# Expert gate and up weights in 1 MB transfers of 8 KB runs, with the gathered activations at a column distance of four

## The chip, the cores and the metric

One core of one Trainium2 chip runs the whole program in one launch. The metric is the device time of that launch in microseconds; lower is better. Three runs of the kernel before gave a median of 1222.58 us (1222.43 to 1223.75).

## The reference, cut to what matters

A layer of a bidirectional encoder on 256 tokens of 2048 columns, all in float32: a combined input projection, a long convolution and a gated unit, an output projection, and then the part that this change touches, a mixture of 16 experts in 4 groups of 4. A token belongs to one group and, in it, to two experts.

```python
p_grp = softmax(h @ w_rg + b_rg);  grp = argmax(p_grp)          # one group of experts a token
top_v, top_i = top_k(le[grp], 2)                                 # two experts in it
act = silu(einsum('bsd,edf->bsef', h, w_gate)) * einsum('bsd,edf->bsef', h, w_up)
x   = x + einsum('bsef,efd->bsd', act * comb[..., None], w_down) # w_gate, w_up: 16 x 2048 x 512
```

The sum over `d`, the 2048 rows of `w_gate` and `w_up`, may be taken in any order, if the columns of `h` are paired with the same rows.

## The kernel before

**Units.** All weights come in units of 1024 floats on 128 partitions (512 KB): two blocks of 128 rows of the weight by 512 columns. A unit passes four engines. SyncE's queue (SP) issues its load. ScalarE (ACT) rounds it to a high part in TensorE's fast float32 format (`w_hi`, `w_more`, `w_hi_last`; L485). VectorE (DVE) subtracts to get the low part (L886). TensorE (PE) multiplies the activations by both (L1968, L1970, L1973 for gate and up; L2038, L2040, L2043 for down). The hi and lo parts lie in a ring of six.

**Slots.** In the expert part the loads go into 16 slots, 0 to 7 in `raw` and 8 to 15 in `raw_more`. Unit `u` of a group goes to slot `u % 16`. Its load is issued when unit `u-16` has been split by VectorE, or, if that is a whole unit (below), when TensorE is through with it. SP takes the loads in order, so one that waits holds all behind it.

**Groups.** The expert part makes four passes, one for a group of experts, in an order found at run time for passes 1 to 3 (pass 0 is group 0). A pass has 96 units: gate and up of expert 0 (units 0 to 15), gate and up of expert 1 (16 to 31), down of expert 0 (32 to 39), gate and up of expert 2 (40 to 55), down of expert 1, gate and up of expert 3 (64 to 79), down of expert 2 (80 to 87) and down of expert 3 (88 to 95). Passes 0 and 2 are of kind 3: up to 128 tokens, with a hi and a lo part of the activations, so six matmuls a unit. Passes 1 and 3 are of kind 2: up to 64 tokens, the hi part in columns 0 to 63 and the lo part in 64 to 127 of one stationary tile, so four matmuls a unit. There, unit 5 of each gate and each up (units 5, 13, 21, 29, 45, 53, 69, 77) is a whole unit: it is not split, and TensorE multiplies it as plain float32 (L1962).

**Rows and columns.** In passes 1 to 3 a unit of gate or up holds 256 consecutive rows of the weight, two on each partition: partition `p` takes rows `256u + 2p` and `256u + 2p + 1`, one run of 4 KB in memory. To match, the activations are gathered with columns at a distance of two: `gather_all(r)` (L1929, during pass 0, eight times) multiplies `wide_t[:, b, paired_rows(k)]` as the stationary operand by the selection matrices of passes 1 to 3. `gather_store(r)` (ScalarE, L710) writes the result over the columns just read, in blocks of 128 neighbouring values. Later `take_hi` (ScalarE, L720) and `take_lo` (VectorE, L1389 for kind 2, L1392 for kind 3) make the hi and lo parts for the next pass, four times a pass, at units 85 to 92 of pass 0 and at 34 to 50 of passes 1 and 2. The lo part of pass 2, `left_lo`, lies in `wide_r` and is the stationary operand of L1970. Down's units have runs of 4 KB for the first three experts of a pass and runs of 2 KB for the last one; pass 0 has runs of 2 KB for gate and up.

**The end.** After the last unit of pass 3 come its matmuls, the split of the result, a scatter back to the tokens, a norm and the store.

Of the kernel before, what the change touches and what calls it, by code (L numbers as in the profile page):

```python
# [33 lines left out]
P = 128  # L34
L = 256
TB = L // P
D = 2048
KD = D // P
# [77 lines left out]
def build(nc, x, w_in, w_hy_out, w_sg_out, w_out, w_gate, w_up, w_down, b_in, filt_w3, hy_skip,  # L116
# [4 lines left out]
    with ctx:  # L121
# [176 lines left out]
        x_stored = [None, wide_k[:, 0, :, 0:HALF], wide_k[:, 1], wide_k[:, 0, :, HALF:CAP]]  # L298
# [12 lines left out]
        def _(sp):  # L311
# [7 lines left out]
            def load_m(i8, p, u, src):  # L319

                if u - RAW_M in whole_units(p):
                    sp.wait_ge(unit_done, 8 * i8 + (u - RAW_M + 1))
                else:
                    sp.wait_ge(lo_done, split_count(i8, p, u - RAW_M))
                if u < RAW:

                    sp.wait_ge(lo_done, 8 * M8 - RAW + u + 1)
                elif u == RAW:

                    sp.wait_ge(unit_done, 8 * M8)  # L330
                s = u % RAW_M
                sp.dma_start(slot_m(u), src).then_inc(ld[s], 16)

            def rows(w):
                return w.rearrange("(u j p) n -> u p j n", j=UK, p=P)
# [51 lines left out]
            def expert(i8, p, pos, e, kinds):  # L387

                for kind in kinds:
                    if kind in "gu":  # L390
                        w = (w_gate if kind == "g" else w_up)[0]
                        for u in range(8):
                            block_ = w[bass.ds(e, 1), u * UK * P:(u + 1) * UK * P, :]
                            if 0 < p < GROUPS:
                                src = block_.rearrange("e (p j) n -> p (e j) n", j=UK)
                            else:
                                src = block_.rearrange("e (j p) n -> p (e j) n", p=P)
                            load_m(i8, p, pos, src)
                            pos += 1
# [64 lines left out]
        def _(act):  # L464
# [14 lines left out]
            def splits_m(i8, i, p, lo_, hi_, hooks={}):  # L479

                for u in range(lo_, hi_):
                    if u not in whole_units(p):
                        act.wait_ge(ld[u % RAW_M], loaded_m(i, u))
# [223 lines left out]
            def gather_store(r):  # L707

                act.wait_ge(S["ga_all"], r + 1)
                nc.scalar.activation(wide_k[:, :, UK * r:UK * (r + 1)],  # L710
                                     bank[:, 3].rearrange("p (c b s) -> p b c s", c=UK, b=TB),
                                     ACT.Copy).then_inc(S["ga_stored"], 1)

            def take_hi(n, i8, q):

                act.wait_ge(S["ga_stored"], 8)
                act.wait_ge(unit_done, 8 * i8 + (80 if n == 1 else 0))
                got = x_stored[n][:, 4 * q:4 * q + 4]
# [146 lines left out]
        def _(dve):  # L865
# [518 lines left out]
            def take_lo(n, q):  # L1384

                dve.wait_ge(S["ga_hi"], 4 * n + q + 1)
                ks = slice(4 * q, 4 * q + 4)
                if KINDS[n] == 2:
                    V.tensor_tensor(xg_hi[:, ks, HALF:CAP], x_stored[n][:, ks], xg_hi[:, ks, 0:HALF],  # L1389
                                    ALU.subtract).then_inc(S["ga_lo"], 1)  # L1390
                else:
                    V.tensor_tensor(left_lo[:, ks], x_stored[n][:, ks], xg_lo[:, ks],  # L1392
                                    ALU.subtract).then_inc(S["ga_lo"], 1)

            def y_evac(n, q):
# [166 lines left out]
        def _(pe):  # L1562
# [369 lines left out]

# [15 lines left out]
            def group(i8, i, p, first, last):  # L1948
# [5 lines left out]
                def products(u0, n, hi, lo, dst, start, stop, k0=0):  # L1954

                    for u in range(u0, u0 + n):
                        ks = [(j, k0 + UK * (u - u0) + j) for j in range(UK)]
                        opens, closes = start and u == u0, stop and u == u0 + n - 1
                        if u in whole_units(p):
                            pe.wait_ge(ld[u % RAW_M], loaded_m(i, u))  # L1960
                            for j, k in ks:
                                last = mm(bank[0:HALF, dst], x_stored[p][:, k], slot_m(u)[:, j],  # L1962
                                          start=False, stop=False)
                        else:
                            from_hi, from_lo = ring(p, u)
                            pe.wait_ge(hi_done, split_count(i8, p, u))
                            for j, k in ks:
                                mm(bank[:, dst], hi[:, k], from_hi[:, j], start=opens and j == 0, stop=False)  # L1968
                                if kind == 3:
                                    mm(bank[:, dst], lo[:, k], from_hi[:, j], start=False, stop=False)  # L1970
                            pe.wait_ge(lo_done, split_count(i8, p, u))
                            for j, k in ks:
                                last = mm(bank[:, dst], hi[:, k], from_lo[:, j], start=False,  # L1973
                                          stop=closes and j == UK - 1)
# [4 lines left out]
                x_hi, x_lo = (xg_lo, left_lo) if static_le(i, 2) and i == 2 else (xg_hi, xg_lo)  # L1979

                def gate(e):

# [38 lines left out]
                def down(e):  # L2021

                    pe.wait_ge(S["act_lo_s"], PER * i + e + 1)
                    if e == PER - 1:
                        for c in range(4):
                            products(DOWN_AT[e] + 2 * c, 2, act_h[e % 2], act_l[e % 2], 4 + c, False, True)
                        return
                    for h in range(2):
                        for k in range(FE // P):
# [168 lines left out]
```

## Time and profile before

| | |
|---|---|
| median of three runs | 1222.58 us |
| the profiled execution | 1220.7 us, of which span 1218.9 us |
| granted TensorE clock | 0.996 (its 2.4 GHz level nearly throughout) |
| TensorE, VectorE, ScalarE busy | 98%, 76%, 59% of the span |
| expert part | from about 660 us to the end |
| packets of the DMA engines | 133404 for 329.52 MB |

Busy TensorE is an upper bound, since the ends of matmuls are modelled. The expert part is where VectorE and the DMA engines are busy nearly all of the time too, so that the share of an engine over the whole span says little; each stretch has to be read by itself.

### The profile page before, as it was taken

How to read it: one execution, taken by the hardware profiler on the slowest of the kernel's cores; microseconds unless marked ns; L12 is line 12 of the kernel's file. 1: busy time of each engine (PE TensorE's matmuls, PEld its weight loads, DVE VectorE, ACT ScalarE, POOL GpSimd, SP SyncE). 2: the span in 40 equal slices, each digit the busy share in tenths (PEclk: the TensorE clock that was granted, in tenths of full speed). 3: DMA queues.
4: the chain of work that ended last, by engine and by line, in shares of the span. 5: the costliest groups of instructions: out<-in, count | busy, mean ns of one | idle time of the engine just before them, and what ended most of it. 6: DMA issues, size and time to landing. Idle time of an engine off the chain costs nothing.

```text
span 1218.9 us, 15580 instructions
## 1 busy us (share of the span) xinstructions
PE 1192.8 (98%) x5334; PEld 941.2 (77%) x5334; DVE 926.7 (76%) x1055; ACT 720.5 (59%) x827; POOL 8.2 (1%) x12
## 2 busy tenths in 40 slices
PE   9999999999999999999999999999999999999995
PEld 7788888768778788888888888886667788876763
DVE  5657766667868765556555897679999999989987
ACT  5654455443244244444444776667888878777885
POOL 0000000000000000000000000000000000000001
PEclk9999999999999999999999999999999999999998
DMA  9586665654445466676553999989999999999994
GB/s 346 183 302 176 202 173 175 205 173 148 143 159 163 130 201 196 199 235 232 195 169 118 365 384 323 308 298 367 394 409 401 409 409 409 402 346 390 409 406 162
DMA packets 133404, 329.52 MB, mean 270 GB/s; under 512 B 11500, under 2 KB 12749, under 8 KB 132818
## 3 DMA queue, kind: packets, MB, share of 16 engines
q1 hardware_dynamic: 128112, 319.86, 73.9%
q10 hardware_dynamic: 5218, 8.74, 2.2%
q8 instruction: 39, 0.64, 0.2%
q14 instruction: 35, 0.29, 0.1%
HBM read 326.46 MB, written 2.10 MB: 270 GB/s over the span
## 4 chain that ended last, share of the span: by engine, by line
PE 84%; DVE 10%; DMA 2%; ACT 2%; issue 1%; DVEq 0%; ACTq 0%; SPq 0%
PE bank L1576 15%; PE bank L1577 15%; PE bank L1583 15%; PE bank L1973 7%; PE bank L1968 7%; DVE w_lo L886 5%; PE bank L1970 5%; PE bank L2038 2%; PE bank L2043 2%; PE bank L1709 2%; PE bank L2040 2%; DVE w_more L886 2%; PE bank L1962 2%; DMA raw_more<-in_w_up 1%; DVE w_lo_last L886 1%; PE bank L1727 1%
## 5 line engine op out<-in xcount | busy, mean ns | idle before, releaser
L875 DVE TENSOR_TENSOR w_lo<-raw,w_hi 128x1024 fp32r<-128x1024 f32 x212 | 257.2, 1223 | 179.1 <-ACT w_hi L471 177.1
L471 ACT ACTIVATE w_hi<-raw 128x1024 fp32r<-128x1024 f32 x212 | 223.5, 1059 | 256.8 <-PE bank L1583 256.5
L1576 PE MATMUL bank<-w_hi,feat_hi 128*128 128x512 f32 x632 | 253.7, 401 | 1.1 <-ACT w_hi L471 1.1
L1577 PE MATMUL bank<-w_hi,feat_lo 128*128 128x512 f32 x632 | 246.3, 390 | 0.0
L1583 PE MATMUL bank<-w_lo,feat_hi 128*128 128x512 f32 x632 | 169.2, 389 | 0.0
L886 DVE TENSOR_TENSOR w_lo<-raw_more,w_hi 128x1024 fp32r<-128x1024 f32 x125 | 148.8, 1221 | 16.9 <-ACT w_hi L485 15.5
L886 DVE TENSOR_TENSOR w_lo<-raw,w_hi 128x1024 fp32r<-128x1024 f32 x117 | 138.8, 1221 | 8.7 <-ACT w_hi L485 7.1
L1576 PEld LDWEIGHTS bank<-w_hi,feat_hi 128*128 128x128 f32 x632 | 118.7, 188 | 28.7 <-issue 3.6
L1577 PEld LDWEIGHTS bank<-w_hi,feat_lo 128*128 128x128 f32 x632 | 118.7, 188 | 26.5 <-issue 2.9
L1583 PEld LDWEIGHTS bank<-w_lo,feat_hi 128*128 128x128 f32 x632 | 118.6, 188 | 25.0
L485 ACT ACTIVATE w_hi<-raw_more 128x1024 fp32r<-128x1024 f32 x125 | 127.9, 1054 | 13.3 <-PE bank L1973 6.5
L485 ACT ACTIVATE w_hi<-raw 128x1024 fp32r<-128x1024 f32 x117 | 120.4, 1055 | 20.6 <-PE bank L1973 12.4
L1968 PE MATMUL bank<-w_hi,mid_hi 128*128 128x512 f32 x232 | 81.8, 404 | 0.0
L1973 PE MATMUL bank<-w_lo,mid_hi 128*128 128x512 f32 x232 | 74.0, 400 | 2.3 <-DVE w_lo L886 2.2
L1973 PEld LDWEIGHTS bank<-w_lo,mid_hi 128*128 128x128 f32 x232 | 42.1, 188 | 17.3 <-DVE w_lo L886 9.0
L1968 PEld LDWEIGHTS bank<-w_hi,mid_hi 128*128 128x128 f32 x232 | 42.5, 188 | 14.9 <-ACT w_hi L485 4.9
L2038 PE MATMUL bank<-w_hi,act_hi 128*128 128x512 f32 x136 | 48.8, 397 | 0.0
L1576 PE MATMUL bank<-w_hi,mid_hi 128*128 128x512 f32 x120 | 47.0, 391 | 0.0
L1577 PE MATMUL bank<-w_hi,mid_lo 128*128 128x512 f32 x120 | 46.7, 389 | 0.0
L2043 PE MATMUL bank<-w_lo,act_hi 128*128 128x512 f32 x136 | 42.3, 392 | 0.0
L886 DVE TENSOR_TENSOR w_lo_last<-raw,w_hi_last 128x1024 fp32r<-128x1024 f32 x31 | 37.8, 1221 | 3.6 <-ACT w_hi_last L485 3.5
L886 DVE TENSOR_TENSOR w_more<-raw,w_more 128x1024 fp32r<-128x1024 f32 x32 | 39.1, 1220 | 1.6 <-ACT w_more L485 1.3
(333 smaller groups left out, 1864.0 us busy)
## 6 DMA issues: line engine op xcount, KB each, us to landing
raw<-in_w_in SPq DMA_DIRECT2D x144, 512.0 KB, 4.4
raw<-in_w_gate SPq DMA_DIRECT2D x96, 512.0 KB, 8.4
raw_more<-in_w_up SPq DMA_DIRECT2D x96, 512.0 KB, 7.6
raw<-in_w_down SPq DMA_DIRECT2D x64, 512.0 KB, 10.4
raw_more<-in_w_down SPq DMA_DIRECT2D x64, 512.0 KB, 10.9
raw<-in_w_out SPq DMA_DIRECT2D x32, 512.0 KB, 4.3
raw_more<-in_w_gate SPq DMA_DIRECT2D x32, 512.0 KB, 10.0
raw<-in_w_up SPq DMA_DIRECT2D x32, 512.0 KB, 10.6
```

The lines of the kernel that those rows point to most:

```text
L471: nc.scalar.activation(w_hi[:, u % SPLIT], raw[:, u % RAW], ACT.Copy).then_inc(hi_done, 1)
L485: nc.scalar.activation(ring(p, u)[0], slot_m(u), ACT.Copy).then_inc(hi_done, 1)
L875: V.tensor_tensor(w_lo[:, u % SPLIT], slot(u), w_hi[:, u % SPLIT], ALU.subtract).then_inc(lo_done, 1)
L886: V.tensor_tensor(to_lo, slot_m(u), to_hi, ALU.subtract).then_inc(lo_done, 1)
L1576: mm(acc[b], hi[:, k, cols], w_hi[:, s, j], start=first and j == 0, stop=False)
L1577: mm(acc[b], lo[:, k, cols], w_hi[:, s, j], start=False, stop=False)
L1583: last = mm(acc[b], hi[:, k, cols], w_lo[:, s, j], start=False, stop=final and j == UK - 1)
L1968: mm(bank[:, dst], hi[:, k], from_hi[:, j], start=opens and j == 0, stop=False)
L1970: mm(bank[:, dst], lo[:, k], from_hi[:, j], start=False, stop=False)
L1973: last = mm(bank[:, dst], hi[:, k], from_lo[:, j], start=False, stop=closes and j == UK - 1)
L2038: mm(bank[:, dst + j], hi, from_hi[:, j], start=start, stop=False)
L2043: last = mm(bank[:, dst + j], hi, from_lo[:, j], start=False, stop=False)
```

## The change

In passes 1 to 3 two neighbouring units of gate or up are loaded by one transfer of 1 MB into two neighbouring slots. Partition `p` takes rows `512q + 4p` to `512q + 4p + 3`, one run of 8 KB. The transfer is issued when both slots are free (`place_free` for `u` and for `u + 1`), and both units wait for the semaphore of the even one. The gather takes columns at a distance of four. It writes back at a distance of four as well, so that what it leaves in `wide` (`wide_q`) and in `left_lo` has its neighbouring values 16 bytes apart; that is read by `take_hi`, `take_lo`, the whole units' stationary operand and the stationary operand of L1970 in pass 2. Down, pass 0 and all before it stay as they were.

```diff
+NEAR = 2 * UK
-def paired_rows(k):
-    u, j = k // UK, k % UK
-    return slice(u * UK * P + j, (u + 1) * UK * P, UK)
+def near_rows(k):
+    q, j = k // NEAR, k % NEAR
+    return slice(q * NEAR * P + j, (q + 1) * NEAR * P, NEAR)
+def in_pair(p, u):
+    return 0 < p < GROUPS and any(0 <= u - at < 16 for at in GATE_AT)
...
-            return 16 * (96 // RAW_M) * i + 16 * (before_m + u // RAW_M + 1)
+            return 16 * (96 // RAW_M) * i + 16 * (before_m + u // RAW_M + 1 - with_neighbour(i, u))
+        def halves_of(p, u):
+            return [u - u % 2] if in_pair(p + u // 96, u % 96) else [u]
...
-        wide_k = wide[:].rearrange("p (b k s) -> p b k s", b=TB, k=KD)
-        left_lo = wide_r[:].rearrange("p (b k s) -> p b k s", b=TB, k=KD)[:, 1]
+        wide_q = wide[:].rearrange("p (b q s j) -> p b q j s", b=TB, q=KD // NEAR, j=NEAR)
+        left_lo = wide_r[:].rearrange("p (b q s j) -> p b q j s", b=TB, q=KD // NEAR, j=NEAR)[:, 1]
...
+            def load_pair(i8, p, u, src):
+                place_free(i8, p, u)
+                place_free(i8, p, u + 1)
                 s = u % RAW_M
+                dst = raw[:, s:s + 2] if s < RAW else raw_more[:, s - RAW:s - RAW + 2]
+                dst = dst.rearrange("p t j n -> p (t j) n")
+                sp.dma_start(dst, src).then_inc(ld[s], 16)
...
-                            if 0 < p < GROUPS:
-                                src = block_.rearrange("e (p j) n -> p (e j) n", j=UK)
+                        if 0 < p < GROUPS:
+                            for u in range(0, 8, 2):
+                                load_pair(i8, p, pos, w[bass.ds(e, 1), u * UK * P:(u + 2) * UK * P, :].rearrange(
+                                    "e (p j) n -> p (e j) n", j=NEAR))
+                                pos += 2
...
-                nc.scalar.activation(wide_k[:, :, UK * r:UK * (r + 1)],
+                nc.scalar.activation(wide_q[:, :, r // 2, UK * (r % 2):UK * (r % 2) + UK],
...
-                  last = mm(bank[:, 3, c * 2 * CAP:(c + 1) * 2 * CAP], wide_t[:, b, paired_rows(UK * r + c)],
+                  last = mm(bank[:, 3, c * 2 * CAP:(c + 1) * 2 * CAP], wide_t[:, b, near_rows(UK * r + c)],
```

## Rows read from the trace of the kernel before

**Rows 1.** The page, sections 2 and 3: all packets; SP's queue, packets, MB, share.

```profile
DMA packets 133404, 329.52 MB, mean 270 GB/s; under 512 B 11500, under 2 KB 12749, under 8 KB 132818
q1 hardware_dynamic: 128112, 319.86, 73.9%
```

**Rows 2.** Windows: length, busy PE, PEld, DVE, ACT, POOL (instructions), clock, DMA share, GB/s.

```profile
829.00:958.00 129.00, 126.63 (x525) 87.92 (x523) 126.35 (x129) 107.62 (x124) 0.00 (x0) 1.00 1.02 398
958.00:1070.00 112.00, 111.93 (x497) 91.75 (x498) 102.84 (x101) 84.76 (x88) 0.00 (x0) 1.00 1.03 407
1158.00:1198.00 40.00, 38.07 (x163) 26.15 (x161) 36.04 (x34) 32.61 (x36) 0.00 (x0) 1.00 0.97 378
```

**Rows 3.** Chain that ended last, from 1140 us: start, us, what.

```profile
1158.13 16.83 DMA raw_more<-in_w_up
1183.51 12.37 DMA raw_more<-in_w_down
1198.43 1.23 DVE w_lo L886
```

**Rows 4.** Timeline of ACT (start, us, what, idle before) in pass 3's last up.

```profile
1169.88 1.06 ACT L485 ACTIVATE w_hi_last<-raw_more 128x1024 fp32r<-128x1024 f32 x1 [0.22 <-DMA raw_more<-in_w_up]
```

**Rows 5.** DMA view, windows 1158:1172, 1189:1194 and 542:548: packets; queue, packets, MB, share.

```profile
q1 hardware_dynamic: 1569, 5.71, 102.3%
...
DMA packets 1008, 1.94 MB, mean 389 GB/s; under 512 B 62, under 2 KB 62, under 8 KB 1007
q1 hardware_dynamic: 1007, 1.94, 105.4%
...
DMA packets 438, 2.34 MB, mean 390 GB/s; under 512 B 45, under 2 KB 45, under 8 KB 188
q1 hardware_dynamic: 438, 2.34, 97.4%
```

**Rows 6.** Landings (raw_more 1098:1110, 845:852; raw 1158:1172); SP's wait and PE, 1100:1106.

```profile
DMA to landing us min/median/max: 4.5/6.6/7.9
...
DMA to landing us min/median/max: 3.9/5.3/6.9
...
DMA to landing us min/median/max: 14.9/15.7/16.6
...
SPq L332 <- PE bank L1962: 4.3, 1, 4.3
...
1101.76 1.93 PE L1962 MATMUL bank<-raw_more,wide 128*64 128x512 f32 x4
```

**Rows 7.** Timelines of ACT and DVE around one unit (pass 2, unit 8).

```profile
953.07 1.06 ACT L485 ACTIVATE w_hi<-raw_more 128x1024 fp32r<-128x1024 f32 x1 [0.22 <-DMA raw_more<-in_w_up]
...
954.97 2.35 DVE L886 TENSOR_TENSOR w_lo<-raw_more,w_hi 128x1024 fp32r<-128x1024 f32 x2
```

**Rows 8.** Groups by shape: 805:900 on DVE; then the whole span.

```profile
L1392 DVE TENSOR_TENSOR wide_r<-wide,mid_lo 128x512 fp32r<-128x512 f32 x4 | 2.7, 685 | 0.0
L1389 DVE TENSOR_TENSOR mid_hi<-wide,mid_hi 128x256 fp32r<-128x256 f32 x4 | 1.7, 418 | 0.0
...
L1081 DVE TENSOR_TENSOR z_all<-bank,z_all 128x512 f32<-128x512 f32 x8 | 5.2, 687 | 4.4 <-PE bank L1727 4.4
L710 ACT ACTIVATE wide<-bank 128x512 f32<-128x512 f32 x8 | 4.8, 600 | 25.1 <-PE bank L1929 25.1
```

**Rows 9.** Weight loads by shape; then two pieces of the chain (start, us, what).

```profile
L1929 PEld LDWEIGHTS bank<-perm_all,wide 128*128 128x128 f32 x64 | 12.5, 195 | 1.6
L1666 PEld LDWEIGHTS bank<-ident,zt 128*128 128x128 f32 x48 | 5.5, 140 | 2.4 <-ACT zt L532 1.8
L1688 PEld LDWEIGHTS bank<-ident,z_all 128*128 128x128 f32 x32 | 4.1, 208 | 1.6 <-DVEq L1015 1.5
...
787.63 1.73 PE bank L1929 x8
...
889.51 1.73 PE bank L2013 x16
```

More of the change, by code:

```diff
@@ L260, in loaded_m, with with_neighbour @@
             before_m = M8 if u % RAW_M < RAW else 0
-            return 16 * (96 // RAW_M) * i + 16 * (before_m + u // RAW_M + 1)
+            return 16 * (96 // RAW_M) * i + 16 * (before_m + u // RAW_M + 1 - with_neighbour(i, u))
+        def with_neighbour(i, u):
+            if u % 2 == 0:
+                return 0
+            end = 96 * i + u if static_le(i, GROUPS - 1) else 96 * GROUPS - 1
+            return sum(1 for n in range(u % RAW_M, end + 1, RAW_M) if in_pair(n // 96, n % 96))
+        def halves_of(p, u):
+            return [u - u % 2] if in_pair(p + u // 96, u % 96) else [u]
         def comb_slot(n):
@@ L296, in build @@
         wide_t = wide[:].rearrange("p (b d) -> p b d", b=TB)
[L297 to L299 removed]
+        wide_q = wide[:].rearrange("p (b q s j) -> p b q j s", b=TB, q=KD // NEAR, j=NEAR)
+        x_stored = [None, wide_q[:, 0, :, :, 0:HALF], wide_q[:, 1], wide_q[:, 0, :, :, HALF:CAP]]
+        left_lo = wide_r[:].rearrange("p (b q s j) -> p b q j s", b=TB, q=KD // NEAR, j=NEAR)[:, 1]
         vt_c = vt.rearrange("p (c t) -> p c t", c=CT)
@@ L317, in load, with place_free @@
                 sp.dma_start(raw[:, u % RAW], src).then_inc(ld[u % RAW], 16)
-            def load_m(i8, p, u, src):
+            def place_free(i8, p, u):
                 if u - RAW_M in whole_units(p):
@@ L330, in load_m @@
                     sp.wait_ge(unit_done, 8 * M8)
+            def load_m(i8, p, u, src):
+                place_free(i8, p, u)
+                sp.dma_start(slot_m(u), src).then_inc(ld[u % RAW_M], 16)
+            def load_pair(i8, p, u, src):
+                place_free(i8, p, u)
+                place_free(i8, p, u + 1)
                 s = u % RAW_M
-                sp.dma_start(slot_m(u), src).then_inc(ld[s], 16)
+                dst = raw[:, s:s + 2] if s < RAW else raw_more[:, s - RAW:s - RAW + 2]
+                dst = dst.rearrange("p t j n -> p (t j) n")
+                sp.dma_start(dst, src).then_inc(ld[s], 16)
             def rows(w):
@@ L391, in expert @@
                         w = (w_gate if kind == "g" else w_up)[0]
-                        for u in range(8):
-                            block_ = w[bass.ds(e, 1), u * UK * P:(u + 1) * UK * P, :]
-                            if 0 < p < GROUPS:
-                                src = block_.rearrange("e (p j) n -> p (e j) n", j=UK)
[L396 to L399, printed above, removed]
+                        if 0 < p < GROUPS:
[3 more added lines that the diff above has]
+                                pos += 2
+                        else:
+                            for u in range(8):
+                                load_m(i8, p, pos, w[bass.ds(e, 1), u * UK * P:(u + 1) * UK * P, :].rearrange(
+                                    "e (j p) n -> p (e j) n", p=P))
+                                pos += 1
                     elif kind == "r":
@@ L482, in splits_m @@
                     if u not in whole_units(p):
-                        act.wait_ge(ld[u % RAW_M], loaded_m(i, u))
+                        for v in halves_of(p, u):
+                            act.wait_ge(ld[v % RAW_M], loaded_m(i, v))
                         act.wait_ge(unit_done, 8 * i8 + (0 if p == 0 and u < RING else slot_user(p, u) + 1))
@@ L717, in take_hi @@
                 act.wait_ge(unit_done, 8 * i8 + (80 if n == 1 else 0))
-                got = x_stored[n][:, 4 * q:4 * q + 4]
+                got = x_stored[n][:, q]
                 dst = xg_lo if n == 2 else xg_hi
@@ L1388, in take_lo @@
                 if KINDS[n] == 2:
-                    V.tensor_tensor(xg_hi[:, ks, HALF:CAP], x_stored[n][:, ks], xg_hi[:, ks, 0:HALF],
+                    V.tensor_tensor(xg_hi[:, ks, HALF:CAP], x_stored[n][:, q], xg_hi[:, ks, 0:HALF],
                                     ALU.subtract).then_inc(S["ga_lo"], 1)
                 else:
-                    V.tensor_tensor(left_lo[:, ks], x_stored[n][:, ks], xg_lo[:, ks],
+                    V.tensor_tensor(left_lo[:, q], x_stored[n][:, q], xg_lo[:, ks],
                                     ALU.subtract).then_inc(S["ga_lo"], 1)
@@ L1959, in products @@
                         if u in whole_units(p):
-                            pe.wait_ge(ld[u % RAW_M], loaded_m(i, u))
+                            for v in halves_of(p, u):
+                                pe.wait_ge(ld[v % RAW_M], loaded_m(i, v))
                             for j, k in ks:
-                                last = mm(bank[0:HALF, dst], x_stored[p][:, k], slot_m(u)[:, j],
+                                last = mm(bank[0:HALF, dst], x_stored[p][:, k // NEAR, k % NEAR], slot_m(u)[:, j],
                                           start=False, stop=False)
@@ L1967, in products @@
                             for j, k in ks:
-                                mm(bank[:, dst], hi[:, k], from_hi[:, j], start=opens and j == 0, stop=False)
+                                mm(bank[:, dst], hi[k], from_hi[:, j], start=opens and j == 0, stop=False)
                                 if kind == 3:
-                                    mm(bank[:, dst], lo[:, k], from_hi[:, j], start=False, stop=False)
+                                    mm(bank[:, dst], lo[k], from_hi[:, j], start=False, stop=False)
                             pe.wait_ge(lo_done, split_count(i8, p, u))
                             for j, k in ks:
-                                last = mm(bank[:, dst], hi[:, k], from_lo[:, j], start=False,
+                                last = mm(bank[:, dst], hi[k], from_lo[:, j], start=False,
                                           stop=closes and j == UK - 1)
@@ L1977, in products @@
                             f()
-                x_hi, x_lo = (xg_lo, left_lo) if static_le(i, 2) and i == 2 else (xg_hi, xg_lo)
+                x_hi = [(xg_lo if static_le(i, 2) and i == 2 else xg_hi)[:, k] for k in range(KD)]
+                x_lo = [left_lo[:, k // NEAR, k % NEAR] if static_le(i, 2) and i == 2 else xg_lo[:, k]
+                        for k in range(KD)]
                 def gate(e):
@@ L2025, in down @@
                         for c in range(4):
-                            products(DOWN_AT[e] + 2 * c, 2, act_h[e % 2], act_l[e % 2], 4 + c, False, True)
+                            products(DOWN_AT[e] + 2 * c, 2, [act_h[e % 2][:, k] for k in range(4)],
+                                     [act_l[e % 2][:, k] for k in range(4)], 4 + c, False, True)
                         return
```

## The prediction

> **What bounds the kernel now.** Start with the page's DMA totals: 133404 packets, 128112 of them on SP's queue [rows 1]. The change touches only the expert part, so the next view is the windows, one for a stretch with one limit. From 829 to 958 us, which is pass 1, VectorE is busy 126.35 of 129 us while the DMA engines move 398 GB/s. From 958 to 1070 us (most of pass 2) TensorE leads with 111.93 of 112 us; 497 matmuls there, nearly all of 512 columns, are one each 0.225 us. From 1158 to 1198 us nothing is full but the loads [rows 2]. The reader is to see that the limit changes hands, and that a faster transfer is worth something only where the chain runs through one.
>
> The chain of waits has two long DMA pieces, 16.83 us from 1158.13 and 12.37 us from 1183.51, and after them the last split at 1198.43 [rows 3]. So the end follows the landing of the last loads. ScalarE shows the pace: it rounds a unit in 1.06 us and has waited 0.22 us for it, 1.28 us a unit [rows 4]. Loads issued there land 15.7 us after their issue, some 12 units deep [rows 6], so here the rate and not the latency counts. Around 950 us the same pace does no harm: unit 8 of pass 2 is rounded at 953.07, done at 954.13, and VectorE takes it at 954.97, behind its own work [rows 7].
>
> How far back does the unbroken stream reach that ends with the last landing? SP waits 4.3 us for the whole unit 13 of pass 3, TensorE is through with it at 1103.7, and the load of unit 29 that goes there lands 4.5 us later, the shortest flight of that window [rows 6]. Behind it the queue stays full to the end. The time before is therefore the landing of unit 29 (about 1108.2) plus what is behind it plus the tail.
>
> **The change, part by part.** *Packets.* Passes 1 to 3 have 64 units of gate and up each. 192 units of 128 packets of 4 KB become 96 transfers of 128 packets of 8 KB: 12288 data packets fewer, and 96 times 16 semaphore packets fewer. SP's queue goes from 128112 to 114288 [rows 1].
>
> *Price of a packet.* In 1158 to 1172 us all data packets are of 4 KB: 14 us x 16 engines x 1.023 = 229.2 us, less 1.6 us for 176 small ones, over 1393 gives 163.4 ns. In 1189 to 1194 all are of 2 KB: 84.3 us, less 0.6, over 945 gives 88.6 ns. A packet of 8 KB occurs in 542 to 548, mixed: 438 packets, 45 small, 143 of 2 KB (12.7 us), 250 of 8 KB, 93.5 us in all; that leaves 80.4 us, or 322 ns [rows 5]. Two of 4 KB cost 327. The straight line through 2 and 4 KB gives 313. So a packet of 8 KB saves 5 to 14 ns, and a pair, with eight such packets on each engine, 0.04 to 0.11 us. I take 0.07, between the two, since the mixed window is short. With 0.07 for a pair the behind-the-queue stretch of pass 3 gains: after unit 29 come 17 pairs (30/31, eight of expert 2, eight of expert 3), 17 x 0.07 = -1.2 us, bounds -0.7 and -1.9. The 24 units of 4 KB of down and the 8 of 2 KB stay.
>
> *The pair waits for two slots.* Where the queue is 10 us deep this costs nothing. At pair 28/29 of pass 3 it does: unit 28 was issued before SP's wait of 4.3 us and is now issued behind it, at 1103.7. One MB then lands one unit's 1.28 us later than 4.5, at 1109.5, or, with the shortest flight seen at such a place, 3.9 us [rows 6], at 1108.9; if the queue ahead still covers the start, at 1108.0. Against 1108.2 this is +1.2 to -0.2. I take +0.6. The same place in pass 1 costs up to 1 us of the lead of the loads, in a stretch that VectorE fills, and nothing in the end.
>
> *The first of a pair lands later,* by up to 1.28 us less what has been saved, and the second is rounded behind it, 1.0 us after. Unit 8 of pass 2 had 0.84 us between ScalarE's end and VectorE's start [rows 7]. By then 33 units of pass 1 and eight of pass 2 were in the full stream, 20 pairs x 0.07 = 1.4 us gained, less the 1 us lost at 28/29, so it comes 0.9 us late: just at the edge, 0.1 us or nothing. In pass 3, where VectorE waits for landings, the lateness is there but the end hangs on units 80 to 95, which are single and land with the stream. Cost 0; if the cover were gone, one rounding, 1.0 us. What queues behind ScalarE's wait is its next hook and then VectorE; SP isn't among them while flights are near 15 us.
>
> *Distance of four.* Eight writes by `gather_store` (600 ns each) fall where ScalarE waits 25.1 us for L1929: hidden. `take_lo` reads, and in pass 2 writes, at a distance of four: 685 ns (L1392) and 418 ns (L1389). The only rows with a distance are of two: L1081 writes and reads so and takes 687 ns against 685 [rows 8]. No row has four. Bounds: nothing, or the element cost doubled. An element costs (685 - 418) / 256 = 1.04 ns, so L1389 would gain 0.27 and L1392 0.54 us. I take nothing, as the nearest row is L1081.
>
> *Weight loads at distance four.* 64 of L1929, 128 of L1970 in pass 2, 64 of the whole units. At distance two L1929's load takes 195 ns. A transpose's load takes 140 ns for neighbours and 208 for a distance of two (L1688) [rows 9], so distance can cost a load. But a load streams beside the matmul before it: sixteen of L2013, with 64 columns and so bound by loads, take 1.73 us, 108 ns each. L1929 runs at 1.73 / 8 = 216 ns and L1970 at 225. A load of double stream, 216 ns, still fits. Cost 0; bound at double, about 5 ns x 64 = 0.3 us.
>
> A rule of the Trainium skill speaks against this change. Advanced Engine Details and Errata, SBUF Cachelines, says that SBUF has lines of 16 bytes, that two hits on a line are needed to hide its latency, and that a new line for each access costs performance. A distance of four floats is a new line for each value, a distance of two is not. L1081 at two is free, as the rule has it; no row shows four. By the rule the sum would be that of rival 1, by the row nearest to it zero.
>
> **Sum.** -1.2 + 0.6 = -0.6 us on 1220.7, so 1220.1 for the profiled execution. The median before lies 1.9 us above that execution, which gives 1222.0.
>
> **Rivals.** *1. Values 16 bytes apart cost VectorE and ScalarE double.* In pass 0, three takes in VectorE's full stretch before pass 1: 3 x 0.27 = 0.8 us. In pass 1, four of L1392: 4 x 0.54 = 2.1 us, of which its few idle gaps (some 1.3 us up to 930) take up most; +0.8 to +1.3. In pass 2 they hide behind TensorE. With -0.6 that is +1.0 to +1.5: 1223.8. For it: the rule above. Against it: L1081.
>
> *2. The weight load is slower than double* (the other side). It decides once a load streams over some 223 ns; at three times 108 it is 324 ns, and 128 x (324 - 225) + 64 x (324 - 216) = 12.7 + 6.9 = +19.6 us; at 2.3 times, 248 ns, +5.0 us. Result 1226 to 1241. For it: L1688's 68 ns more. Against it: L1929's load, at distance two, still fits into its 216 ns.
>
> *3. The queue never runs dry and packets are cheapest:* 21 pairs from unit 22 on x 0.11 = -2.3 us: 1220.3. Against it: 28/29 waits for one slot.
>
> *4. The runs are cut into 4 KB on the way:* no packet saved, +0.6: 1223.2. Against it: 250 packets of 8 KB exist in the trace [rows 5].
>
> **How the numbers follow.** A difference within 0.2% (2.4 us) can't be told from no change here. Forecast 0.44, rival 1 0.18, rival 2 0.10, rival 3 0.12, rival 4 0.06, what I don't see 0.10. Same: 0.44, 0.15 of rival 1, 0.06 of rival 3, 0.06 of rival 4: 0.71. Faster: 0.06 of rival 3 and 0.05 unseen: 0.11. Slower: 0.03, 0.10 and 0.05: 0.18. The range takes in rivals 1, 3 and 4 with their bounds: -3.1 us for pairs that save 0.11 and no drain, with 0.8 us for the measurement, to +2.9 for rival 1 with no gap to take it up: 1219.5 to 1225.5.
>
> **What would show it.** SP's queue at 114288 packets; some 417 GB/s in 1158 to 1172, where 5.71 MB in 14 us are now 408; the load for unit 28/29 of pass 3 landing about 5.5 us after issue; L1392 at 685 and L1389 at 418 ns (rival 1: about 1220 and 690); L1929 at 1.73 us for eight with weight loads of 195 to 300 ns (rival 2: above 2 us). The prediction is wrong if TensorE is seen waiting for landings before 1158 us, or if a matmul of L1970 is over 0.23 us apart from the next.

## The result and the profile after

The changed kernel takes 1227.04 us (median of eight runs, 1225.83 to 1228.11), the kernel before, beside it on the same chip, 1222.86 us (eight runs, 1221.97 to 1224.28). The ratio is 1.0032, 95% interval [1.0023, 1.0041]: slower by 0.3%, clear of the noise, and outside the range of 1219.5 to 1225.5 us. Forecast were 1222.0 us, with a chance of 0.71 that no difference could be told. The profiled executions have spans of 1224.4 and 1218.9 us, 5.5 apart. The medians are 4.2 apart: the profiled execution of before took 1220.7 us, 2.2 under the median here, that of after 1226.4, 0.7 under its own. So some 1.3 us of the 5.5 is scatter.

The page after, its packet lines (answer to [rows 1]):

```profile
DMA packets 119580, 329.51 MB, mean 269 GB/s; under 512 B 9965, under 2 KB 11214, under 8 KB 106707
q1 hardware_dynamic: 114288, 319.85, 73.0%
```

The transfers do what was said, to the packet, and in 1158 to 1172 us they run at 421 GB/s, where some 417 were expected. The groups by shape of the kernel after, from 640 us on (line, engine, operation, tiles, shapes, count | busy us, mean ns of one | idle before), answer to [rows 8] and [rows 9]:

```profile
L1423 DVE TENSOR_TENSOR wide_r<-wide,mid_lo 128x512 fp32r<-128x512 f32 x4 | 4.5, 1113 | 0.0
L1420 DVE TENSOR_TENSOR mid_hi<-wide,mid_hi 128x256 fp32r<-128x256 f32 x8 | 4.9, 615 | 0.0
L741 ACT ACTIVATE wide<-bank 128x512 f32<-128x512 f32 x8 | 8.6, 1079 | 23.5 <-PE bank L1960 23.5
L751 ACT ACTIVATE mid_lo<-wide 128x512 fp32r<-128x512 f32 x4 | 4.6, 1151 | 0.0
L1960 PEld LDWEIGHTS bank<-perm_all,wide 128*128 128x128 f32 x64 | 15.6, 325 | 0.3
L2002 PEld LDWEIGHTS bank<-w_hi,wide_r 128*128 128x128 f32 x80 | 24.7, 309 | 3.4
L1994 PEld LDWEIGHTS bank<-raw_more,wide 128*64 128x64 f32 x32 | 5.6, 199 | 6.6 <-issue 6.6
```

The same groups of the kernel before that are not among its rows above:

```profile
L720 ACT ACTIVATE mid_lo<-wide 128x512 fp32r<-128x512 f32 x4 | 2.5, 618 | 0.0
L1970 PEld LDWEIGHTS bank<-w_hi,wide_r 128*128 128x128 f32 x80 | 15.0, 188 | 3.4
L1962 PEld LDWEIGHTS bank<-raw_more,wide 128*64 128x64 f32 x32 | 3.7, 136 | 7.6 <-issue 7.6
```

Everything that reads or writes `wide` and `left_lo` at a distance of four floats has become dearer: L1392, now L1423, went from 685 to 1113 ns, L1389/L1420 from 418 to 615, L710/L741 from 600 to 1079, and the three kinds of weight load by 121 to 130 ns (128 columns) and 63 ns (64 columns). Nothing else changed its price.

What the dearer loads do to TensorE stands in the chain after (start, us, what): eight matmuls of the gather take 1.86 us, where [rows 9] had 1.73.

```profile
770.75 1.86 PE bank L1960 x8
779.47 1.86 PE bank L1960 x8
```

The windows after, 958 to 1070 and 1158 to 1198 (length, busy PE, PEld, DVE, ACT, POOL, clock, DMA share, GB/s):

```profile
958.00:1070.00 112.00, 111.75 (x491) 95.78 (x490) 104.79 (x104) 86.28 (x90) 0.00 (x0) 1.00 1.01 402
1158.00:1198.00 40.00, 38.74 (x164) 26.82 (x163) 36.33 (x35) 32.10 (x38) 0.00 (x0) 1.00 1.02 410
```

TensorE is as full as in [rows 2] but gets through 491 matmuls and not 497 in the window of pass 2 (the same window of the clock; the work in it is 3.6 us later). The loads are faster: 410 against 378 GB/s in the last window, partly because they now reach further into it.

**Where the time went.** The clearest view is one made from the timelines: the start of VectorE's split of the same unit in both kernels, later minus earlier. All kernels of this study stand in it. The expert part starts up to 2.7 us apart from one execution to the next (work ahead of it that no edit touches), so each row has its own difference at unit 24 of pass 0 taken off, which the second column shows. Each row is one execution. Up to unit 60 of pass 1 kernels with the same layout agree within 0.25 us; behind it the landings have their own scatter. Microseconds later than the kernel before:

```
kernel            taken off | pass 0  pass 1  pass 1  pass 2  pass 3  pass 3  pass 3
                            | u94     u60     u94     u90     u30     u54     u94
after               -0.22   |  1.77    3.50    3.60    4.76    4.87    6.92    5.99
layout_only          1.05   |  1.99    3.75    3.85    5.00    5.12    5.15    5.64
nodrain             -0.25   |  1.78    3.52    3.63    4.78    4.93    5.39    4.49
compact             -0.01   |  1.17    1.14    1.16    1.15    1.13    2.16    1.17
compact_nodrain      1.69   |  1.15    1.05    1.14    1.31    1.35    1.32    0.41
compact_single       1.07   |  1.32    1.25    2.52    2.50    2.51    2.99    4.02
all_pairs           -0.01   |  1.11    1.05    1.06    1.06    1.05    1.02   -0.61
distance_two         1.75   |  0.02    0.04    0.83    1.36    1.37    1.35    1.13
pairs_4k            -0.01   |  0.01   -0.03    0.43    0.72    0.77    2.19    1.82
down_pairs           2.71   |  0.21    0.21    0.70    0.68    0.67    0.64   -0.05
```

The changed kernel has lost 4.87 us by unit 30 of pass 3, before the loads bound anything: 1.77 in pass 0 (gather and the first takes), 1.73 in pass 1 (exactly four of L1423, 4 x 0.43 = 1.71), 1.16 in pass 2. Then 2.05 more by unit 54, and 0.93 comes back by the end. Those two come from the loads. The last load of weights lands at 1202.53 and not 1197.15. The chain waits for landings earlier than in [rows 3], and ends otherwise (start, us, what):

```profile
1136.75 14.83 DMA raw<-in_w_up
1151.60 1.07 ACT w_more L516
...
1155.54 13.73 DMA raw<-in_w_gate
...
1185.81 1.23 DVE w_more L917
...
1202.85 2.27 DVE w_lo L917 x2
```

A landing at 1151.60 holds it up where the first such piece of [rows 3] ends at 1174.96. Units 46, 48, 50, 52 and 54 of pass 3, each the first of its pair, are split 1.1 us after they land (46 lands at 1141.63 and is split at 1142.75), no more than ScalarE's rounding takes; in the kernel before, unit 46 has 3.8 us between the two (1133.80 and 1137.57). At the end it is the other way round: no landing stands in the chain after 1169.3, from 1185.81 on VectorE works without a gap, and the last unit, rounded by 1203.8, is split at 1203.9, when VectorE comes to it.

The place where the loads lose is the pair 28/29 of pass 3, and before it 20/21. SP's waits between 1095 and 1116 (us in total, times, longest), before and after:

```profile
SPq L332 <- PE bank L1962: 8.1, 2, 4.3
```

```profile
SPq L339 <- PE bank L1994: 9.6, 2, 6.1
```

The pair 28/29 is issued at 1108.42 and lands 7.7 us later; unit 29 alone landed 4.5 us after its issue. Windows before and after, 1098 to 1104 (the last number is GB/s):

```profile
1098.00:1104.00 6.00, 6.00 (x22) 3.61 (x23) 6.00 (x7) 3.91 (x4) 0.00 (x0) 1.00 1.02 410
```

```profile
1098.00:1104.00 6.00, 5.77 (x25) 4.26 (x24) 6.00 (x7) 4.38 (x5) 0.00 (x0) 1.00 0.87 298
```

The changed kernel's queue moves 112 GB/s less here, 0.67 MB over 6 us or 1.6 us at the full rate, while SP holds a whole pair back for one slot. The window alone doesn't show that the pair is the reason: the kernel of experiment 1 has no pair, and it moves 293 GB/s in the same window and has its unit 29 land 7.2 us after the issue. What the pair adds is read from experiments 4 and 8.

### The profile page after: what moved, and what is told of

Read it like the earlier page. It is cut to its first block, busy times and chain, and to the rows that moved or that the text cites. A ratio compares the mean times of both kernels' runs of the same rounds, so it can differ in the third digit from the quotient of the medians.

```text
span 1224.4 us, 15421 instructions
## 1 busy us (share of the span) xinstructions
PE 1198.1 (98%) x5334; PEld 952.4 (78%) x5334; DVE 929.1 (76%) x1055; ACT 723.8 (59%) x827; POOL 8.1 (1%) x12
## 4 chain that ended last, share of the span: by engine, by line
PE 81%; DVE 14%; DMA 2%; ACT 2%; issue 1%; DVEq 0%; ACTq 0%; SPq 0%
PE bank L1607 15%; PE bank L1608 15%; PE bank L1614 15%; DVE w_lo L917 7%; PE bank L2000 7%; PE bank L2005 7%; PE bank L2002 5%; PE bank L1740 2%; DVE w_more L917 2%; DVE w_lo_last L917 2%; PE bank L2078 2%; PE bank L2073 2%; PE bank L2075 2%; PE bank L1994 1%; PE bank L1960 1%; DMA raw<-in_w_up 1%
## 5 line engine op out<-in xcount | busy, mean ns | idle before, releaser
L917 DVE TENSOR_TENSOR w_more<-raw,w_more 128x1024 fp32r<-128x1024 f32 x32 | 39.0, 1220 | 2.7 <-ACT w_more L516 2.4
L917 DVE TENSOR_TENSOR w_lo_last<-raw,w_hi_last 128x1024 fp32r<-128x1024 f32 x31 | 37.8, 1220 | 3.9 <-ACT w_hi_last L516 3.7
```

The lines of the kernel that those rows point to most:

```text
L917: V.tensor_tensor(to_lo, slot_m(u), to_hi, ALU.subtract).then_inc(lo_done, 1)
```

## The experiments

Theory A: 16 bytes between values double an access, on the engines and in the weight load; pairs cost only where the queue runs low, and save behind it. Theory B: the waits of the pairs are what costs. Each ratio is to the kernel before on the same chip; 1 to 4 ran together on one chip, 5, 6, 9 and 10 on a second, 7 and 8 on a third.

**1. The layout alone.** Each unit is loaded singly, in two runs of 4 KB out of the same rows.

```
-    load_pair(i8, p, pos, w[... u * UK * P:(u + 2) * UK * P, :] "e (p j) n -> p (e j) n", j=NEAR)
+    for v in range(2):
+        load_m(i8, p, pos + v, w[... same rows ...] "e (p t j) n -> p t (e j) n", t=2, j=UK)[:, v])
```

> The whole layout at distance four, but each unit loaded by itself (512 KB, runs of 4 KB at a pitch of 8 KB), so no wait for two slots and no packets of 8 KB. Theory A (values 16 bytes apart are read and written at half speed; by the two traces the gather costs 1.3 us, the takes of pass 0 0.4, those of pass 1 1.7, the matmuls of pass 2 1.2): 4.6 us over the kernel before, a ratio near 1.0037, and L1423 at about 1110 ns. Theory B (the loss comes from pairs that wait for two slots and land together): within 0.8 us of the kernel before.

Measured: 1227.78 us, ratio 1.0042 [1.0029, 1.0056], span 1225.9. The whole loss is there with no pair in the kernel: 5.12 us at unit 30 of pass 3 in the table, where the changed kernel has 4.87. Its landings are late too: unit 36 of pass 3 lands 5.81 us later than in the kernel before (start taken off), 0.7 more than its work is late. Its groups by shape have the prices of after:

```profile
L2003 PEld LDWEIGHTS bank<-w_hi,wide_r 128*128 128x128 f32 x80 | 24.7, 309 | 3.4
L1424 DVE TENSOR_TENSOR wide_r<-wide,mid_lo 128x512 fp32r<-128x512 f32 x4 | 4.5, 1121 | 0.0
```

**2. The pairs alone.** The layout before; two units in one transfer, still in runs of 4 KB.

```
-    "e (p j) n -> p (e j) n", j=NEAR
+    "e (t p j) n -> p (e t) (j n)", t=2, j=UK
```

> The layout of before (distance two, neighbours in what is stored), but two units of gate or up in one transfer of 1 MB into two slots, in runs of 4 KB. Theory A: the pair costs only where the queue runs dry, 2 us in pass 3 (pairs 20/21 and 28/29 wait for a whole unit's slot) and saves 1.3 us less than the changed kernel for want of 8 KB packets: +2.0 to +2.5 us, a ratio near 1.0018. Theory B: the whole loss, +4 us or more, a ratio of 1.0033.

Measured: 1223.66 us, ratio 1.0014 [1.0005, 1.0023], span 1221.3. All prices are those of before (L1423 682 ns). It loses nothing up to pass 1's unit 60, some 0.8 by pass 3, and then 1.4 between units 30 and 54 of pass 3: the wait for two slots, with nothing saved to pay for it. So the pair's wait costs, but less than a third of what the layout does. The ratio is a little under the 1.0018 expected, which lies within the interval.

**3. Stored as neighbours.** Pairs of 8 KB and the gather at four as in the change, but its results are put side by side (the even half is parked in another tile until the odd one comes), so that all later reads and writes are of neighbours.

```
-        wide_q = wide[:].rearrange("p (b q s j) -> p b q j s", ...)
+        wide_q = wide[:].rearrange("p (b q j s) -> p b q j s", ...)
...
+                if r % 2:
+                    nc.scalar.activation(wide_q[:, :, r // 2, 0:UK], kept, ACT.Copy)
+                nc.scalar.activation(wide_q[:, :, r // 2, UK:NEAR] if r % 2 else kept, made, ...
```

> The changed kernel with its 8 KB pairs and its gather at distance four, but what is gathered is stored as neighbours again: the even half of a block of 512 columns is parked in a free tile and copied over when the odd half has been gathered (one more ScalarE copy of 512 values in four of eight stores). Theory A: takes and pass 2 at their old price, left are the gather's 1.3 us and the pairs' net 0.8 us: +2 us over before, a ratio of 1.0017. Theory B: as the changed kernel, 1.0032.

Measured: 1222.74 us, ratio 1.0005 [0.9996, 1.0014], span 1220.6. That is less than the 1.0017 expected, outside the interval: the 1.7 us between the spans are 0.4 between the medians, since the profiled execution of before lies well under its medians (1220.7 against 1222.3 on this chip). The losses of pass 1 and pass 2 are gone all the same (1.17, 1.16 and 1.15 us in the table). What remains is the gather's weight load, in the groups by shape:

```profile
L1964 PEld LDWEIGHTS bank<-perm_all,wide 128*128 128x128 f32 x64 | 15.6, 325 | 0.3
L2006 PEld LDWEIGHTS bank<-w_hi,wide_r 128*128 128x128 f32 x80 | 15.0, 188 | 3.4
L1427 DVE TENSOR_TENSOR wide_r<-wide,mid_lo 128x512 fp32r<-128x512 f32 x4 | 2.7, 683 | 0.0
```

**4. The same, without the drain.** In passes 1 and 3 four pairs have a slot that a whole unit holds (20/21, 28/29, 44/45 and 68/69); these are loaded singly.

```
+    held = any(u - u % 2 + v - RAW_M in NATIVE[p] for v in range(2)) if 0 < p < GROUPS else False
-    return 0 < p < GROUPS and any(...)
+    return 0 < p < GROUPS and not held and any(...)
```

> As compact, and the three pairs a pass of kind 2 whose slot is held by a whole unit and the one whose neighbour is (20/21, 28/29, 44/45, 68/69) are loaded as two single units in runs of 4 KB. Theory A: the queue runs dry no more than before, the other pairs save 0.09 us each in pass 3, some 1.3 us: with the gather's 1.3 us that is 0 to +0.3 us against before, a ratio of 1.0000 to 1.0003. Theory B: at most half of the loss goes, 1.0015 or more.

Measured: 1222.51 us, ratio 1.0001 [0.9991, 1.0010], span 1220.7. The table shows the step of pass 3 gone (1.35, 1.32, then 0.41; the kernel of experiment 3 has 1.13, 2.16, 1.17), 1.0 us at the end. In the ratio that is too little to see.

**5. The gather's load alone.** Storage as in 3, single loads as in 1.

> Gather at a distance of four, its results stored as neighbours, every unit loaded alone in two runs of 4 KB. It leaves one thing of the layout alone: the weight loads of the gather. Theory A (16 bytes between values double an access): the gather's matmuls stand 232 ns apart and not 216, 16 us over 64 of them is +1.0 to +1.3 us in all, a ratio of 1.0010; every other operation as before. Theory B (the layout costs nothing, waits do): no change, 1.0000.

Measured: 1224.95 us, ratio 1.0018 [1.0009, 1.0026], span 1224.0. At the end of pass 0 it is 1.32 us late and at unit 60 of pass 1 1.25, as expected. Then it loses 1.3 us at the end of pass 1 and 1.5 in pass 3. No price explains these, since its operations cost what they cost in experiment 3; both are waits for landings. At unit 78 of pass 1 VectorE waits 1.3 us for a rounding that has waited for its load. Unit 79 lands 3.2 us later than in the kernel before (start taken off), and 1.5 of that come from unit 75, which lands 2.80 us behind the one ahead of it and not 1.27. In pass 3 the loads are 3.8 us late where the work is 2.5 late. Why they land late is not shown. Part of it is scatter: the profiled execution took 1226.33 us, 1.4 above the median. In the next kernel, too, the loads are late in pass 1, by 1.5 us from unit 50 on.

**6. A distance of two.** As 1, but gather, storage and takes at a distance of two floats, 8 bytes, and each unit holds the rows that it held before the change.

```
-    q, j = k // NEAR, k % NEAR                  # rows of the gather
+    u, j = k // UK, k % UK
-        wide_q = wide[:].rearrange("p (b q s j) -> p b q j s", b=TB, q=KD // NEAR, j=NEAR)
+        wide_q = wide[:].rearrange("p (b q s j) -> p b q j s", b=TB, q=KD // UK, j=UK)
```

> Gather and storage both at a distance of two (8 bytes), single loads. Theory A: nothing is lost, since two values still share 16 bytes: the takes of VectorE at about 685 and 418 ns, the gather 216 ns apart, a ratio of 0.9995 to 1.0010 with the storing activation perhaps a little slower. If any distance in storage costs as four did: takes of over 1000 ns, and a ratio of about 1.004.

Measured: 1222.67 us, ratio 1.0005 [0.9997, 1.0014], span 1221.9. The prices in its groups by shape are before's:

```profile
L752 ACT ACTIVATE mid_lo<-wide 128x512 fp32r<-128x512 f32 x4 | 2.7, 663 | 0.0
L1426 DVE TENSOR_TENSOR wide_r<-wide,mid_lo 128x512 fp32r<-128x512 f32 x4 | 2.8, 688 | 0.0
L2006 PEld LDWEIGHTS bank<-w_hi,wide_r 128*128 128x128 f32 x80 | 15.6, 195 | 3.4
```

VectorE takes 688 ns at two and 1113 to 1121 at four: it is the 16 bytes, not that there is a distance. So L1081 of [rows 8] was a true row and a bad neighbour. The weight load isn't quite free at two: 195 ns and not 188, and in pass 2 this kernel loses 0.53 us. The distance from the start of the matmul ahead to that of L2006, and from there to the next, is together 4.3 ns more than before (means of the timeline), 0.55 us over 128.

**7. The price by distance.** A kernel that computes none of the layer and returns its input: VectorE and ScalarE read and write 256 values at 1, 2, 3, 4 and 8 floats, four times round, and TensorE loads 128 weight columns at the same distances.

```
V.tensor_tensor(from_v[d][:], x_all[:, 0, 0:S * d:d], x_all[:, 1, 0:S], ALU.subtract)
V.tensor_tensor(to_v[d][:, 0:S * d:d], x_all[:, 0, 0:S], x_all[:, 1, 0:S], ALU.subtract)
mm(bank[:, 1], held_r[d][:, 0:P * d:d], moving_r[:], start=True, stop=True)
```

> A kernel that computes none of the layer (its output is x): 256 values a partition read or written at distances of 1, 2, 3, 4 and 8 floats by VectorE (subtract) and ScalarE (copy), and weight loads of 128 columns at the same distances. Theory A, lines of 16 bytes: 1 and 2 cost the same, 4 and 8 nearly twice as much a value on both engines (VectorE some +200 ns for 256 values, ScalarE +250), 3 between them or as 4; a weight load at 4 and 8 some 125 ns longer than at 2, at 2 some 60 longer than at 1; 8 is no dearer than 4. Rival (cost grows with the distance): each step of the distance adds, and 8 is twice as dear as 4.

Its timeline of VectorE, one round in the order of the distances, a read and a write each (start, us, what):

```profile
18.55 0.42 DVE L64 TENSOR_TENSOR v_reads_at<-x_all 128x256 f32<-128x256 f32 x1
19.01 0.42 DVE L65 TENSOR_TENSOR v_writes_at<-x_all 128x256 f32<-128x256 f32 x1
19.47 0.43 DVE L64 TENSOR_TENSOR v_reads_at<-x_all 128x256 f32<-128x256 f32 x1
19.93 0.43 DVE L65 TENSOR_TENSOR v_writes_at<-x_all 128x256 f32<-128x256 f32 x1
20.39 0.49 DVE L64 TENSOR_TENSOR v_reads_at<-x_all 128x256 f32<-128x256 f32 x1
20.92 0.50 DVE L65 TENSOR_TENSOR v_writes_at<-x_all 128x256 f32<-128x256 f32 x1
21.45 0.61 DVE L64 TENSOR_TENSOR v_reads_at<-x_all 128x256 f32<-128x256 f32 x1
22.10 0.61 DVE L65 TENSOR_TENSOR v_writes_at<-x_all 128x256 f32<-128x256 f32 x1
22.74 0.61 DVE L64 TENSOR_TENSOR v_reads_at<-x_all 128x256 f32<-128x256 f32 x1
23.39 0.62 DVE L65 TENSOR_TENSOR v_writes_at<-x_all 128x256 f32<-128x256 f32 x1
```

0.42, 0.43, 0.49, 0.61, 0.61 us for 1, 2, 3, 4, 8; reads and writes alike. ScalarE's round, its reads:

```profile
40.92 0.42 ACT L81 ACTIVATE a_reads_at<-x_all 128x256 f32<-128x256 f32 x1
...
41.81 0.43 ACT L81 ACTIVATE a_reads_at<-x_all 128x256 f32<-128x256 f32 x1
...
42.74 0.54 ACT L81 ACTIVATE a_reads_at<-x_all 128x256 f32<-128x256 f32 x1
...
43.88 0.65 ACT L81 ACTIVATE a_reads_at<-x_all 128x256 f32<-128x256 f32 x1
...
45.25 0.66 ACT L81 ACTIVATE a_reads_at<-x_all 128x256 f32<-128x256 f32 x1
```

The weight loads, one window for each distance of 1, 2, 3, 4 and 8 (of the first distance the last six loads):

```profile
L94 PEld LDWEIGHTS bank<-moving_r,held_r_at 128*128 128x128 f32 x6 | 1.1, 188 | 0.3
...
L94 PEld LDWEIGHTS bank<-moving_r,held_r_at 128*128 128x128 f32 x16 | 3.1, 193 | 0.6
...
L94 PEld LDWEIGHTS bank<-moving_r,held_r_at 128*128 128x128 f32 x16 | 3.8, 253 | 0.0
...
L94 PEld LDWEIGHTS bank<-moving_r,held_r_at 128*128 128x128 f32 x17 | 4.1, 306 | 0.0
...
L94 PEld LDWEIGHTS bank<-moving_r,held_r_at 128*128 128x128 f32 x17 | 4.2, 329 | 0.0
```

The rival, a price that grows with the distance, falls for VectorE and ScalarE: 8 costs what 4 does. For the weight load it holds in part: 8 is 23 ns dearer than 4, and two floats cost 5 ns and not the 60 expected. VectorE's times fit a count of the 16-byte pieces that a run of values touches. 256 values at 1, 2, 3, 4 and 8 touch 64, 128, 192, 256 and 256 of them. With 0.155 us that a copy of one value takes (it is in the same trace), four costs (0.61 - 0.155) / 256 = 1.78 ns a piece. Three would be 0.155 + 192 x 1.78 ns = 0.50 us, measured 0.49 to 0.50; two 0.155 + 0.228 = 0.38, which is under the 0.42 that the values themselves take, and so free.

**8. The changed kernel without the drain.** The edit of 4 on the changed kernel; distances stay at four.

> The changed kernel, with the three or four pairs of a pass whose slot a whole unit holds loaded singly instead; storage at a distance of four stays. Theory A: the distance's +4.8 us stays, the pair 28/29 of pass 3 no longer costs its 2.2, of which some 1.4 of saving stay: span some 2 us below the changed kernel, ratio to the kernel before 1.002 to 1.003. Theory B (the waits for two slots are most of the loss): ratio 1.000 or below.

Measured: 1226.12 us, ratio 1.0033 [1.0021, 1.0045], span 1222.8. The table has it 4.93 late at unit 30 of pass 3, as the changed kernel, and 4.49 at the end instead of 5.99. The profile shows the 1.5 us; the ratio does not come out below the changed kernel's, so by the time alone this run settles only that theory B falls: without the pairs that wait for a whole unit's slot the loss is still there. In pass 3 it keeps 0.46 us of the step up to unit 54 (4.93 to 5.39), where the changed kernel has 2.05.

**9. Pairs for down.** Layout and gate and up loads of before; the down rows of three experts of each pass come as whole rows of 8 KB, two units in one transfer, and TensorE takes them in that order.

```
-    for h in range(2):
-        for k in range(FE // P):
-            load_m(i8, p, pos, ... k * P:(k + 1) * P, h * W:(h + 1) * W ...)
+    for k in range(FE // P):
+        load_pair(i8, p, pos, w_down[0][bass.ds(e, 1), k * P:(k + 1) * P] "e p (j n) -> p (e j) n", n=N)
```

> The layout and the gate and up loads of the kernel before; the down weights of the first three experts of each pass come as whole rows of 8 KB, two units in one transfer, and are taken in that order. No distance changes. If a pair gives back 0.085 us wherever the queue is full: 12 pairs behind unit 29 of pass 3, -1.0 us, a ratio of 0.9992. If pairs as such cost (the wait for two slots, the first of a pair landing later): +0.5 us or more, 1.0004.

Measured: 1221.73 us, ratio 0.9994 [0.9985, 1.0002], span 1221.2. Between unit 30 of pass 3 and the end it gains 0.72 us in the table (0.67 to -0.05), where 1.0 was expected, too small for the ratio.

**10. All of it.** Experiment 4 with the pairs of 9.

> The neighbour storage with pairs of 8 KB for gate and up (single where a whole unit holds a slot) and for down as well, gather at a distance of four. Theory A: the gather +1.2, 16 gate and up pairs and 12 down pairs behind unit 29 at 0.085 each -2.4, so -1.2 us on the span, a ratio of 0.9990. Theory B: the waits of 28 pairs eat this up, 1.0000 or above.

Measured: 1222.15 us, ratio 1.0002 [0.9993, 1.0012], span 1218.3. The table shows 1.05 late up to unit 54 of pass 3, the gather's price, and -0.61 at the end: 1.6 us gained behind unit 54, where 2.4 were expected. Span and table say a little faster than before, the twelve runs tell no difference, and the 0.9990 expected lies outside their interval. It is the best span of the study and still no version that can be told from the kernel before.

## Why the prediction was wrong

**The step that failed** is the price of the distance of four: "Bounds: nothing, or the element cost doubled. ... I take nothing, as the nearest row is L1081." It came near the upper bound (0.43 us more and not 0.54 for L1423, 0.20 and not 0.27 for L1420), and on both engines. Expected 0, measured 0.6 us of takes in pass 0 (1.77 less the 1.17 of the gather, as experiment 3 has it) and 1.73 in pass 1. The nearest row was the nearest by number and on the other side of a threshold: at two floats a 16-byte piece serves two values, at four one. Experiments 3, 6 and 7 show this from three sides. The rule of the Trainium skill that the prediction set against its own row (Advanced Engine Details and Errata, SBUF Cachelines: lines of 16 bytes, two hits on each needed) gives just this threshold, and the traces agree: 0.43 us at two, 0.61 at four, and no more at eight. Rival 1 was the mechanism, at a chance of 0.18. Its prices were near (about 1220 and 690 ns, measured 1113 and 615), its cover was not: it let the idle gaps of VectorE in pass 1 take up most of four takes, and they took up nothing of the 1.73.

**The weight loads** were the second miss: "A load of double stream, 216 ns, still fits. Cost 0; bound at double ... 0.3 us." The loads went to 325 and 309 ns. They didn't stop the matmuls outright, as rival 2 with 99 ns a matmul had it, but they did not hide either: the gather's eight went from 1.73 to 1.86 us, 16 ns each, and pass 2 lost 1.16 us, 9 ns for each of its 128 matmuls with `left_lo`. In the timeline the two spacings around such a matmul grow from 233 and 229 ns to 238 and 232 (means), 1.0 of the 1.16 us; in experiment 3, whose load takes 188 ns, neither spacing nor pass 2 loses anything. Together 1.17 + 1.16 = +2.3 us for a term of 0 bounded at 0.3. The row that misled was the spacing: that a load's time and a matmul's spacing both leave some room doesn't say how much of a longer load is hidden, and with 128 or 64 in a stretch where TensorE is full, 9 ns each is 1 us. The sign "over 0.23 us apart" came true but decides nothing: the kernel before has 0.229 behind L1970 and 0.233 ahead of it already.

**The pair that waits for two slots** was right in place and too small: +0.6 forecast with +1.2 as the bound, some 2.2 us measured by the landings: unit 36 lands 6.87 us late where TensorE's work is 4.65 late. There are two such pairs in that stretch and not one, 20/21 and 28/29, and the flight behind the second was 7.7 us where 5.5 was expected. Not all of it is the pairs': experiment 1, without any, has 0.7 of it. Without the four pairs unit 36 lands 1.6 us earlier (after to 8) and 0.9 earlier (3 to 4), and at the end they are worth 1.5 and 1.0. Why the landings behind the whole units are later at a distance of four without pairs is open.

**The first of a pair that lands with the second** was given no cost, with the end hanging on later units. Its cover was gone in pass 3 from unit 46 on, as the landings above show, and the step up to unit 54 comes through those first units. By the end 0.93 us of the 2.05 is back, as forecast in kind.

**The saving of a pair** was the forecast one, though the price of a packet that it was taken from was not. In 1165 to 1180 us of experiment 10 nearly all packets are of 8 KB (packets, MB; queue, packets, MB, share):

```profile
DMA packets 864, 6.30 MB, mean 420 GB/s; under 512 B 96, under 2 KB 96, under 8 KB 96
q1 hardware_dynamic: 861, 6.27, 100.8%
```

15 us x 16 engines x 1.008 = 241.9 us, less 0.9 for 96 small ones, over 768 gives 314 ns, where two of 4 KB cost 327 by [rows 5]. That is the straight line's 313 and not the mixed window's 322: 13 ns a packet, which would be 0.10 us a pair. But the engines' share falls as well, from 102.3% to 100.8%, so the landings gain less: two units of expert 2 in pass 3 land every 2.559 us before and every 2.485 us after, 0.074 us a pair. 17 of them are -1.3 us, where the prediction had 0.07 and -1.2. That it hit was in part luck, since 0.07 was a choice in the middle between two prices.

**The sum as it was,** for the two profiled executions: distances +4.9; landings behind the whole units +2.2, of which 1.6 go with the pairs; saving -1.3; -0.2 that the single loads of experiment 1 gain in the same stretch as well; and -0.2 of a start that happened to be earlier. That is 5.4 of the 5.5 us between the spans. Forecast were 0, +0.6 and -1.2. What held: the packets, the saving, and the cover in the stretches that VectorE or TensorE fill (up to unit 60 of pass 1 the pairs of experiment 2 cost nothing). What did not hold: that the end hangs on the last landing, since VectorE came to the last unit 0.1 us after it was rounded; and the sign that the prediction had named, waiting for landings before 1158 us, came true with the chain's piece that ends at 1151.60.

**Open:** why the loads of experiment 5 land late enough to cost 1.3 us at the end of pass 1 and 1.5 in pass 3, and the smaller steps of experiments 2, 6 and 9 at the end of pass 1. Experiment 3, with the same gather beside pairs, has no step in pass 1. `left_lo` at four by itself was not tried: it lies over the tile that it is made from, so that it can't be laid out differently from that.

## What to carry to other kernels

A layout that makes transfers cheaper is paid for by everyone who reads it: here 9 ns on each of 12288 packets of 8 KB, on 16 engines, which count only where the loads are the limit, against 1.7 times the time (1.78 ns and not 1.04 on VectorE) for every value that is touched 16 bytes from the next, which counts wherever that engine leads. Before widening a run in memory, look at the distance that it leaves between values that an engine or a weight load walks over. Put the results of the first strided pass side by side, and don't let a pair wait for a slot that something slow still holds.

A price from a row at another size is no bound when a threshold may lie between. Where a rule with a number in it stands against the row, the row has to lie on the rule's far side before it counts as evidence against it; L1081 at 8 bytes said nothing of 16.

## What had not been expected of the hardware

VectorE and ScalarE cost the same at 4 and at 8 floats, and partly at 3 (0.42, 0.43, 0.49, 0.61, 0.61 us for 256 values on VectorE, 0.42, 0.43, 0.54, 0.65, 0.66 on ScalarE). On VectorE one operand at that distance is enough, read or written.

A weight load of 128 columns takes 188, 193, 253, 306 and 329 ns at 1, 2, 3, 4 and 8 floats, and one of 309 to 325 ns beside a matmul that needs 216 to 227 costs only 8 to 16 ns of spacing: most of a slower load, but not all, stays hidden.
